# Later scaled keys, scan and first exponentials, and a later request for half of the output weights

### What is the reference?

```python
def _rwkv7_step(S, inp):
    r, w, k, v, a, b = inp
    sa = jnp.einsum('bhij,bhj->bhi', S, a)
    S = S * w[:, :, None, :] + sa[..., None] * b[:, :, None, :] + v[..., None] * k[:, :, None, :]
    return S, jnp.einsum('bhij,bhj->bhi', S, r)

def _rwkv7_time_mix(x, wkv0, x_prev, mix, w_rkv, ..., w_out):
    ...
    r = xr @ w_rkv[0]
    k = xk @ w_rkv[1]
    v = xv @ w_rkv[2]
    w_log = -jax.nn.softplus(-(dw0 + jnp.tanh(xw @ dw1) @ dw2)) - 0.5
    decay = jnp.exp(-jnp.exp(w_log.astype(f32)))
    a = jax.nn.sigmoid(aw0 + (xa @ aw1) @ aw2)
    ...
    k = k * (1 + (a - 1) * kk_ka[1])
    ...
    S_fin, o = lax.scan(_rwkv7_step, ...)
    ...
    out = (o.astype(x.dtype) * g) @ w_out
```

### Which lines change?

- VectorE: the last pair of scaled keys (channels 6 and 7) stands in step 19, behind the remainder of step 20's weights, and no longer in step 18. The running sums over the samples (the scan) move from step 19 to step 20.
- ScalarE: the first exponentials (part 0 of `factors(0, ...)`) stand in step 22, behind the weight copy for step 23 and ahead of step 22's eviction, and no longer at the end of step 21. Part 1 stays at the end of step 22.
- SyncE: the first half of the output weights is requested once the last chunk's blocks have been multiplied and the outcome of chunk 4 is there, no longer when the last sample states have been turned. The second half keeps its wait.
- ScalarE, last chunk: the solved part is copied out ahead of the first copy of output weights, no longer behind it.

```diff
@@ -569,6 +569,8 @@
             for h in range(2):
                 if h == 0:
                     sp.wait_ge(S("wkvs_mm"), after("wkvs_mm", 8))
+                    sp.wait_ge(S("gh_mm"), 2 * NCH)
+                    sp.wait_ge(S("o_mm"), NCH - 1)
                 else:
                     sp.wait_ge(S("st_mm"), NCH - 2)
                 n = slot_no(L_WO + h)
@@ -1873,6 +1875,8 @@
                     rx_hi(1)
                 if n + 1 < 24:
                     rw_hi(n + 1)
+                if n == 22:
+                    factors(0, 0)
                 act.wait_ge(S("rkv_mm"), n + 1)
                 copy((kT_, rT, VV)[i][:, c, :], bank(n % 4, T)).then_inc(S("rkv_ev"), 1)
                 if n == 15:
@@ -1892,8 +1896,8 @@
                         rate_out(c)
                 if n >= 20:
                     states_in(n - 20)
-                if n >= 21 and n < 23:
-                    factors(0, n - 21)
+                if n == 22:
+                    factors(0, 1)
 
             for k in range(NCH):
                 chunk(k)
@@ -2024,8 +2028,8 @@
             for c in range(2):
                 act.wait_ge(S("g_mm"), after("g_mm", c + 1))
                 copy(T1[:, c, :], bank(2 * c, T)).then_inc(S("gate_ev"), 1)
+            solved(NCH - 1)
             wide_hi(0, 0, L_WO, 0)
-            solved(NCH - 1)
             for i in range(4):
                 act.wait_ge(S("gn_a"), after("gn_a", i + 1))
                 f(vT_[:, 2 * i:2 * i + 2, 0:256], sgT[:, 2 * i:2 * i + 2, 0:256], ACT.Square).then_inc(S("sq_a"), 1)
@@ -2413,9 +2417,9 @@
                     directions(n - 12)
                 if 16 <= n < 19:
                     scaled_keys(2 * (n - 16))
-                if n == 18:
+                if n == 19:
                     scaled_keys(6)
-                if n == 19:
+                if n == 20:
                     dve.drain()
                     for c in range(NC):
                         dve.tensor_tensor_scan(T3S[:, c, :], rc("scan")[:, TP:T], sgT[:, c, TP:T], 0.0, ALU.mult, ALU.add)
```

### Where does the old version spend its time?

How to read it: one execution, slowest core, us unless ns; L and a number is a source line. 1 busy time by engine, 2 the same in 40 slices (tenths; PEclk the granted TensorE clock), 3 DMA queues, 4 the chain that set the end, 5 groups by cost and what they waited for, 6 DMA issues and landing times.

```text
span 1104.5 us, 23987 instructions
## 1 busy us (share of the span) xinstructions
PE 1033.7 (94%) x10393; PEld 713.6 (65%) x10394; DVE 530.7 (48%) x1052; ACT 368.2 (33%) x744; POOL 66.4 (6%) x101
## 2 busy tenths in 40 slices
PE   5999878898999999999999899999889999999997
PEld 4988878788867644545453799977557545444533
DVE  6866556656767831212122844665546712121215
ACT  3345434444442711111111634664424311101013
POOL 3002000011010000000000112022000000000000
PEclk9999989999999999999999899999989999999998
DMA  9613000024081899999999803449745499999992
GB/s 317 249 49 77 1 3 3 4 61 117 18 280 69 363 367 422 424 423 422 422 423 393 330 1 124 157 161 353 253 178 216 187 424 421 422 424 422 423 410 88
DMA packets 58254, 273.31 MB, mean 247 GB/s; under 512 B 5201, under 2 KB 7770, under 8 KB 34082
## 3 DMA queue, kind: packets, MB, share of 16 engines
q1 hardware_dynamic: 48256, 237.45, 53.8%
q0 software_dynamic: 9264, 33.97, 9.5%
q10 hardware_dynamic: 626, 0.32, 0.1%
HBM read 265.29 MB, written 6.46 MB: 246 GB/s over the span
## 4 chain that ended last, share of the span: by engine, by line
PE 77%; DVE 10%; DMA 6%; ACT 3%; issue 2%; DVEq 1%; ACTq 0%
PE ps L825 72%; DMA arena<-in_moe_w_up 5%; PE ps L969 1%; PE ps L1572 1%; ACT arena L1716 1%; DVE arena L2226 1%; DVE xtm_lo L2661 1%; DVE arena L2534 1%; DMA arena<-in_const 1%; PE ps L1248 1%; PE ps L1392 1%; ACT arena L1719 1%; DVE arena L2334 1%; DVE arena L2364 0%; DVE pwr_lo L2232 0%
## 5 line engine op out<-in xcount | busy, mean ns | idle before, releaser
L825 PE MATMUL ps<-arena 64*64 64x64 f32 (+12 forms) x7464 | 592.2, 319 | 25.4 <-DVE arena L2365 5.9
L825 PEld LDWEIGHTS ps<-arena 64*64 64x64 f32 (+5 forms) x7464 | 317.8, 137 | 269.6 <-issue 208.8
L1719 ACT COPY arena<-ps 128x512 f32<-128x512 f32 (+7 forms) x306 | 125.2, 430 | 289.4 <-PE ps L825 152.4
L2633 DVE TENSOR_TENSOR arena<-arena,ps 128x512 f32<-128x512 f32 x16 | 17.4, 1085 | 162.2 <-PE ps L825 162.2
L1716 ACT ACTIVATE arena<-ps,arena 128x256 f32<-128x256 f32 (+4 forms) x98 | 46.0, 505 | 112.6 <-PE ps L825 81.0
L2644 DVE SCALAR_TENSOR_TENSOR yy_lo<-ps,arena,yy_hi 128x512 fp32r<-128x512 f32 x32 | 22.7, 747 | 123.0 <-ACT yy_hi L1716 123.0
L1716 ACT ACTIVATE pw_hi<-arena 128x1024 fp32r<-128x1024 f32 x40 | 42.3, 1058 | 84.4 <-PE ps L825 84.4
L825 PE MATMUL ps<-px_hi,pw_hi 128*128 128x336 f32 x192 | 63.8, 332 | 1.4 <-DVE pw_lo L2441 1.0
L825 PE MATMUL ps<-px_lo,pw_hi 128*128 128x336 f32 x192 | 61.6, 321 | 0.0
L825 PE MATMUL ps<-px_hi,pw_lo 128*128 128x336 f32 x192 | 61.5, 320 | 0.0
L1716 ACT ACTIVATE yy_hi<-ps,arena 128x512 fp32r<-128x512 f32 x32 | 20.5, 684 | 103.3 <-PE ps L825 103.3
(11 more groups left out here) (249 smaller groups left out, 1376.2 us busy)
## 6 DMA issues: line engine op xcount, KB each, us to landing
arena<-in_moe_w_gate SPq DMA_DIRECT2D x64, 1024.0 KB, 15.6
arena<-in_moe_w_down SPq DMA_DIRECT2D x64, 1024.0 KB, 16.8
arena<-in_moe_w_up SPq DMA_DIRECT2D x64, 1024.0 KB, 18.3
arena<-in_rwkv_w_rkv SPq DMA_DIRECT2D x5, 2048.0 KB, 20.8
arena<-in_w_kv_shared SPq DMA_DIRECT2D x4, 2048.0 KB, 20.2
arena<-in_cache_k POOLq DMA_DIRECT2D x16, 512.0 KB, 5.5
arena<-in_cache_v POOLq DMA_DIRECT2D x16, 512.0 KB, 5.6
arena<-in_rwkv_w_out SPq DMA_DIRECT2D x2, 2048.0 KB, 10.7
```

Of the source, the lines that this page charges most:

```text
L825: return pe.matmul(out, lhsT, rhs, start=start, stop=stop)
L1719: return act.copy(out, in_)
L2633: tt(HH.rearrange("p (k q) -> p q k", k=NF), HS.rearrange("p (q k) -> p q k", k=NF), bank(3).rearrange("p (q k) -> p q k", k=NF), ALU.mult ...
```

### What were the times without the change?

| what | before |
|---|---|
| time, median of three | 1105.31 us |
| the profiled execution | 1106.24 us |
| its span in the trace | 1104.5 us |
| TensorE busy | 1033.7 us (94%) |
| VectorE, ScalarE busy | 530.7 us (48%), 368.2 us (33%) |
| chain that ended last, share of TensorE | 77% |
| granted TensorE clock, 113.40 to 117.10 us | 1.00 |
| granted TensorE clock, 119.88 to 125.32 us | 0.70 |
| granted TensorE clock, 126.19 to 129.90 us | 1.00 |
| output weights, two requests of 2 MB, median to landing | 10.7 us |

### What was expected?

TensorE was taken to bound the kernel where the change acts, through the first projections' 24 steps. 1105.3 - 5.4 - 1.0 = 1098.9 us, stated as 1099.0 us, between 1096.3 and 1103.3.

### Faster or slower?

Run time went down by 0.76%.

| | before | after |
|---|---|---|
| time, median | 1105.26 us (4 runs) | 1097.64 us (4 runs, 1097.24 to 1098.87) |
| ratio | | 0.9924, 95% interval 0.991 to 0.9939 |
| the profiled execution | 1106.24 us | 1098.87 us |
| its span | 1104.5 us | 1097.2 us |
| TensorE's wait <- issue, 20 to 330 us | 7.6 us in 6 waits | 1.6 us in 2 |

The kernel became 7.6 us faster, 1.2 us more than the 6.4 us of the forecast and inside its range.

The account below looks back on a forecast made before the run.

Parts of the forecast that it names:

- The gap of 2.6 us before step 20, from two pairs of scaled keys ahead of the weight remainder: First projections: step 20 starts 2.64 us late; with the second pair behind VectorE's subtraction, nearly 2.6 us are saved.
- The slow step behind the gap, 5.44 us at a granted clock of 0.70, as a consequence of it: First projections, step after the gap: without the idle time the full clock is expected, saving 1.7 us.
- 1.08 us ahead of step 23, from the table load and the first exponentials: First projections: step 23 waits 1.08 us for ScalarE's last weight copy; with the order turned this goes too.
- No cost near 310 us from the later load: Near 310 us: the weight copy, 1.06 us in ScalarE's order, is free if the load has landed by then.
- the 8 of the prediction: First half of the output weights: moved to about 300 us, its 2 MB at 414 GB/s land near 308.
- the 1.7 us of slack that the prediction counted: Near 310 us: the squares end at 311.0 and their sums are not begun before about 312.7.
- About 1 us back in chunk 4, from the transfer that ran beside it: At 267.29 us: TensorE idles 1.39 us while that transfer and outgoing sample states are in flight; about 1 us back.
- Nothing else: Whole kernel: the sum takes off only 5.4 us by the projections' end and 1.0 us for TensorE's later idle time.

### Why was the prediction right, and where a size was off?

The main cause of the measured 7.6 us: TensorE no longer waits for weights in the first projections, 24 steps of 24 matmuls whose weight parts ScalarE (rounded part) and VectorE (remainder) make one step ahead. From step 16 to their end this stretch became 5.55 us shorter in the trace, 42.01 to 36.46 us. The late request of the first half of the output weights gave most of the rest, 1.94 us, in the block of 379 matmuls of 64x64 in chunk 4 of the recurrence.

- *The gap of 2.6 us before step 20, from two pairs of scaled keys ahead of the weight remainder.* Right. VectorE's remainder moved from 118.56 to 115.45 us, and the gap is gone. With only this part of the change the projections took 37.77 us in place of 42.01: 4.24 us for gap and clock, where the prediction's two terms, 2.6 and 1.7, make 4.3.
- *The slow step behind the gap, 5.44 us at a granted clock of 0.70, as a consequence of it.* Right. With the gap gone the step took 3.7 us at 1.00; with only the first exponentials moved, the gap stayed and the step took 5.47 us, at a granted clock of 0.61 between 119.90 and 124.00, so mostly at 1.2 GHz and not 2.4. By the Trainium skill, "TensorE: Matmul & The Clock Gate", section "What's actually happening", the throttled state is the default and activity releases it. By that rule the idle time is the cause of the slow step, and the trace agrees: in each of the five traces with the changed VectorE order, gap and slow step were both gone.
- *1.08 us ahead of step 23, from the table load and the first exponentials.* Right. With only the exponentials moved it vanished and the projections took 1.29 us less, since step 23 behind it also took 3.73 us in place of 3.97; with only VectorE's order changed the wait stayed at 1.08. The two parts, 4.24 and 1.29 us, add up to 5.53 us, against 5.55 for the whole.
- *No cost near 310 us from the later load.* Right in its outcome, with some luck. The first half landed 9.6 us after its request, not the 8 of the prediction, whose own rate gives only 5.1 us for 2 MB and whose other 3 us rest on no row; a half requested on its own took 9.0 us in the kernel before. So ScalarE waited 1.19 us for it, and the squares ended only 6.3 us earlier than before (304.7 against 311.0) where TensorE's work came 8.40 us earlier: they slipped 2.1 us, more than the 1.7 us of slack that the prediction counted. Even so their root came the full 8.40 us earlier (305.57 against 313.97), so the real slack was larger.
- *About 1 us back in chunk 4, from the transfer that ran beside it.* The cause was right and the size too small: the term measured 1.9 us. The prediction counted only part of the one wait in view (1.39 us), while the dense block of 379 small matmuls shrank from 12.16 to 10.22 us. With only the late load it took 10.25 us, with only the projections changed 11.97 us. And with the load put beside the next chunk's block, that one took 12.2 in place of 10.4 us. The outgoing sample states, which the prediction named beside the load, are not needed for it: with them alone the block has no such wait.
- *Nothing else.* Between the two traces another 0.73 us went in the samples' past, the first 256 matmuls behind the projections, and 0.37 us before step 16; 0.33 us were lost between chunk 5 and the output projection, and 0.78 us behind it. From the end of the projections to the second part of the samples' past it took 5.88 to 6.11 us in the five traces with the changed VectorE order and 6.33 to 6.61 us in the three without, so about 0.4 of the 0.73 us may belong to the change; why is open. The 0.33 us is not the load's: a wait of 0.40 us just ahead of the output projection stands in all five traces with the changed VectorE order, whether the load was late or not, and is 0.04 us in the three others. The 0.37 and 0.78 us can't be told from the spread of single traces.

How the transfer holds up small matmuls is shown up to one step. The waits bear the name "issue": the profile shows nothing that TensorE waited for. But each of them ends 1.3 to 1.6 us after the end of a DMA packet of TensorE's instructions. In the kernel before, such a packet starts at 257.04 us and the next only at 264.80, 7.8 us later, where they stand 5.3 us apart with the load out of the way; it ends at 265.75, and the wait ends at 267.29. By count of matmuls from the start of the kernel, the packet starts at matmul 4081 to 4101 in the four traces with the load beside chunk 4, and at 4033 to 4037 in the four without; with the load beside chunk 5 the same happened there (4856, against 4799 to 4807). So with the load in flight the instructions come late, and TensorE waits until they are there. What holds the packet back until it starts, and what fills the last 1.3 to 1.6 us, is not shown.

A load is not the only way to such a wait. In the samples' past TensorE waits 0.20 to 1.61 us in all eight traces with hardly any DMA traffic, and with only the late load two waits of 0.31 and 0.45 us stood behind chunk 4's block. These too end 1.2 to 1.6 us after an instruction packet has ended.

The Trainium skill, "Runtime: NRT & Kernel Launch", section "Instruction fetch mechanics", says that an engine's sequencer streams its instructions by its own DMA queue in 16 KiB blocks, and calls the cost of a block boundary mostly hidden. The profile agrees on the blocks: 85 packets and 1.39 MB in the instruction queue are 16.4 KB each. That the cost is hidden doesn't hold here where small matmuls stand dense: beside a 2 MB transfer 1.04 and 0.66 us came to light.

### What carries over to other kernels?

A helper engine that feeds TensorE from two buffers has about one step of slack (here 3.7 us, of which copy and remainder need 2.3): spread its side work so that no two pieces stand ahead of the same feed, and price a gap with the slow step behind it where the granted clock fell (here 2.6 + 1.7 us; behind the gap of 1.08 us the clock stayed at 1.00). Put function table loads behind the feed too, not ahead of it. And start a large load where TensorE's instructions are few and long, not beside hundreds of small matmuls, as long as it still lands before what needs it. When TensorE waits by "issue" in such a block, look at the packets of the instruction queue.

### What was not expected?

- A 2 MB transfer beside a dense block of small matmuls cost that block 1.8 to 1.9 us, by a late packet of instructions. Part of the cost is easy to overlook: of the 1.94 us that chunk 4's block gave back, the two waits in the chain were 1.39 and 0.17.
- Two halves requested 0.8 us apart landed 9.6 and 13.7 us after their requests: the second half cost only some 5 us more, and the first was hardly later than the halves requested 18 us apart (9.0 and 9.2 us).
- From the output projection to the end the instructions are the same in every kernel here, yet this stretch took from 781.45 to 783.83 us in the traces. A part worth 1.3 us, clear in its own stretch, didn't show in the median of ten runs.
